# Hybrid attention, pooling and GLA step: another order and other places for the output stage's chunks, and the prompt's attention output by tokens

**Trace summary.** The page is one execution under the profiler, slowest core; times in us unless marked ns, Lnnn a source line. Parts: engine busy times, 40 slices in busy tenths (PEclk is TensorE's granted clock), DMA queues, the critical chain, the costliest instruction groups (busy, mean ns, idle before and its releaser), DMA issues.

```text
span 818.7 us, 10228 instructions; the slowest of 8 cores (814.9 to 818.7 us)
## 1 busy us (share of the span) xinstructions
PE 794.3 (97%) x4400; PEld 559.9 (68%) x4400; DVE 485.8 (59%) x388; ACT 422.5 (52%) x367; POOL 31.2 (4%) x49
## 2 busy tenths in 40 slices
PE   5999999999999999999999999999999999999995
PEld 5999989888889778964435666666666665555553
DVE  4773343524333415321266888888888887777785
ACT  5832233414234316232138767777777675666665
POOL 0020000011000110101000000000000000000001
PEclk9999999999999999999999999999999999999998
DMA  8864456365532556999879999999999999999993
GB/s 261 290 194 156 155 180 218 118 212 144 168 107 91 170 170 191 340 285 325 278 238 341 343 345 339 327 341 345 347 327 343 339 347 338 331 341 345 344 327 108
DMA packets 34766, 215.15 MB, mean 263 GB/s; under 512 B 4962, under 2 KB 5012, under 8 KB 15634
## 3 DMA queue, kind: packets, MB, share of 16 engines
q1 hardware_dynamic: 32210, 204.26, 75.1%
q0 software_dynamic: 2224, 9.70, 3.9%
q10 hardware_dynamic: 288, 0.55, 0.3%
HBM read 212.73 MB, written 1.78 MB: 262 GB/s over the span
## 4 chain that ended last, share of the span: by engine, by line
PE 76%; DMA 18%; ACT 3%; DVE 2%; issue 0%; SPq 0%; DVEq 0%; ACTq 0%
PE psum L616 18%; PE psum L618 17%; PE psum L617 17%; PE psum L690 9%; DMA w_raw<-in_w_gate 4%; DMA tab<-in_w_down 4%; DMA general<-in_w_gate 4%; DMA gla_late<-in_w_gate 4%; PE psum L624 4%; PE psum L652 2%; PE psum L631 2%; ACT w_hi L584 1%; DVE w_lo L589 1%; PE psum L861 1%; DMA w_raw<-in_w 1%; PE psum L1156 1%
## 5 line engine op out<-in xcount | busy, mean ns | idle before, releaser
L589 DVE TENSOR_TENSOR w_lo_in<-w_raw,w_hi_in 128x1536 fp32r<-128x1536 f32 (+3 forms) x56 | 92.9, 1666 | 149.7 <-ACT w_hi_in L584 149.4
L584 ACT ACTIVATE w_hi_in<-w_raw 128x1536 fp32r<-128x1536 f32 (+3 forms) x56 | 78.1, 1403 | 139.5 <-PE psum L618 75.8
L616 PE MATMUL psum<-w_hi_in,inputs_split 128*128 128x384 f32 (+4 forms) x432 | 148.6, 344 | 0.0
L617 PE MATMUL psum<-w_hi_in,inputs_split 128*128 128x384 f32 (+4 forms) x432 | 144.5, 335 | 0.0
L618 PE MATMUL psum<-w_lo_in,inputs_split 128*128 128x384 f32 (+4 forms) x432 | 144.4, 335 | 0.0
L616 PEld LDWEIGHTS psum<-w_hi_in,inputs_split 128*128 128x128 f32 (+2 forms) x432 | 76.3, 177 | 19.6 <-issue 17.0
L616 PE MATMUL psum<-w_hi,h_high_part 128*72 128x512 f32 x220 | 87.1, 396 | 1.4 <-DVE w_lo L589 1.3
L618 PE MATMUL psum<-w_lo,h_high_part 128*72 128x512 f32 x220 | 86.6, 394 | 0.0
L617 PE MATMUL psum<-w_hi,h_low_part 128*72 128x512 f32 x220 | 86.5, 393 | 0.0
L618 PEld LDWEIGHTS psum<-w_lo_in,inputs_split 128*128 128x128 f32 (+2 forms) x432 | 76.3, 177 | 2.9
L617 PEld LDWEIGHTS psum<-w_hi_in,inputs_split 128*128 128x128 f32 (+2 forms) x432 | 76.4, 177 | 2.8
(11 more groups left out here) (294 smaller groups left out, 1184.7 us busy)
## 6 DMA issues: line engine op xcount, KB each, us to landing
w_raw<-in_w SPq DMA_DIRECT2D x46, 768.0 KB, 6.7
general<-in_w_gate SPq DMA_DIRECT2D x15, 1024.0 KB, 21.8
general<-in_w_up SPq DMA_DIRECT2D x12, 1024.0 KB, 24.9
general<-in_w_down SPq DMA_DIRECT2D x11, 1024.0 KB, 29.9
w_raw_low_place<-in_w_down SPq DMA_DIRECT2D x9, 1024.0 KB, 33.1
w_raw_high_place<-in_w_up SPq DMA_DIRECT2D x7, 1024.0 KB, 33.8
w_raw_high_place<-in_w_down SPq DMA_DIRECT2D x7, 1024.0 KB, 24.1
w_raw<-in_w_gate SPq DMA_DIRECT2D x6, 1024.0 KB, 26.7
```

The costliest lines, as they stand in the source:

```text
L584: act.activation(w_hi[split_slot(i)][:, x], raw[raw_slot(i)][:, x], ACT.Copy).then_inc(whi_done, 1)
L589: dve.tensor_tensor(w_lo[split_slot(i)][:, x], raw[raw_slot(i)][:, x], w_hi[split_slot(i)][:, x].bitcast(F32), ALU.subtract).then_inc(wlo_ ...
L616: pe.matmul(out, a_hi_, b_hi_, start=first, stop=False, skip_group_check=True)
L617: pe.matmul(out, a_lo_, b_hi_, start=False, stop=False, skip_group_check=True)
```

**Timings so far.**

| | before |
|---|---|
| median of 3 executions | 821.02 us |
| lowest, highest | 819.44, 883.63 us |
| the profiled execution, its time | 820.85 us |
| span of its slowest core (all cores 814.9 to 818.7) | 818.7 us |
| PE busy | 794.3 us, 97% |
| DVE busy | 485.8 us, 59% |
| ACT busy | 422.5 us, 52% |
| DMA | 215.15 MB, mean 263 GB/s |
| chain of waits, by engine | PE 76%, DMA 18%, ACT 3%, DVE 2% |

**Computes.**

```python
h = rmsnorm(x, norm1_g)
qa, ka, va, ub, qc, kc, vc, rc, ga = split(h @ w_in)            # w_in 2048 x 7184
out_a = dilated window attention of qa, ka, va                   # 6 heads x 128
out_b = pooled means of ub, one 128 x 128 map per group, scaled  # 512
g = log_sigmoid(ga @ w_gate2 + b_gate) / 16
# GLA, 4 heads, d_k 96, d_v 192, per chunk of 32 tokens:
b = cumsum(gc); qe = qc * exp(b); ke = kc * exp(-b)
A = where(tril, qe @ ke.T, 0.0)
o = A @ vc + qe @ S
S = exp(bl) * S + (kc * exp(bl - b)).T @ vc
out_c = rmsnorm(o) * gla_norm_g * silu(rc)                       # 768
mix = concat([out_a, out_b, out_c])                              # 2048
x = x + mix @ w_o                                                # 2048 x 2048
h2 = rmsnorm(x, norm2_g)
x = x + (silu(h2 @ w_gate) * (h2 @ w_up)) @ w_down               # 2048 x 5632, twice, and back
y = rmsnorm(x, final_norm_g)
```

**Modification.** The six products per pair of heads of the prompt's attention output swap their operands: the probabilities (64 columns of one head) are the weights, the values move, and the output has tokens on partitions, two heads in the two halves of one bank; three transposes bring it back. In the output stage the first two chunks come ahead of the suffix sums; the prefix products go by tiles between other work instead of by heads in one block; the score products of the own block write bank 3; every chunk moves one place forward against the GLA steps. The chunks' places are dealt anew, and so are the order in which places are reused by the FFN, the order of the loads and the points at which the first three FFN chunks may be split.

```diff
@@ -165,10 +165,10 @@
 IN_AT = (0, 4 * BW, 4 * BW + 4 * (CK + RANK))
 IN_W = (4 * BW, 4 * (CK + RANK), 4 * BW)
 RING = sum(IN_W)
-RAW_O = (20, 13, 5, 6, 10, 14, 15, 16, 17, 18, 19, 4, 12, 3, 7, 8)
-RAW_FF = (11, 6, 10, 21, 9, 22, 4, 20, 13, 5, 12, 3, 7, 8)
-
-SPLIT_AFTER = (6, 8, 10)
+RAW_O = (20, 13, 5, 6, 10, 12, 7, 8, 14, 15, 16, 17, 18, 19, 4, 3)
+RAW_FF = (6, 11, 10, 12, 7, 21, 9, 8, 22, 20, 13, 4, 3, 5)
+
+SPLIT_AFTER = (9, 11, 13)
 
 
 def raw_slot(i):
@@ -306,6 +306,7 @@
         key_pieces = [cring[:, 0, 0:PIECE], cring[:, 1, 0:PIECE], p_a[:, 0:2, :].rearrange("p j t -> p (j t)")[:, 0:PIECE],
                       area(PIECE, base=HA * TA + 5 * DA + HA * MINE + HA * GROUP + PIECE)]
         q_tok = p_d[:, 0:DA]
+        o_tok = p_a[:, 1, 0:HA * OWN]
 
         kc = area(5, CK + RANK, base=0)
         vc = area(5, CV)
@@ -735,8 +736,8 @@
             for i in range(AT["vc0", 2], N_IN - 5):
                 load(sp, i)
 
-            for i in (N_IN + 4, N_IN + 12, N_IN - 5, N_IN + 1, N_IN - 4, N_IN - 3, N_IN - 2, N_IN + 2, N_IN + 3, N_IN - 1, N_IN + 14, N_IN + 15,
-                      N_IN + 5, N_IN + 6, N_IN + 11, N_IN + 13, *range(N_IN + 7, N_IN + 11), *range(N_FFN0, N_CHUNKS)):
+            for i in (N_IN + 4, N_IN + 5, N_IN - 5, N_IN + 1, N_IN - 4, N_IN - 3, N_IN - 2, N_IN + 2, N_IN + 3, N_IN - 1, N_IN + 6, N_IN + 7,
+                      N_IN + 8, N_IN + 9, N_IN + 14, N_IN + 15, *range(N_IN + 10, N_IN + 14), *range(N_FFN0, N_CHUNKS)):
                 load(sp, i)
             sp.wait_ge(wlo_done, split_done(before(raw_slot, N_CHUNKS)))
             sp.dma_start(gf[0:MINE, :], bass.AP(gain_f.tensor, gain_f.offset, [[0, MINE], [1, D]])).then_inc(gf_in, 16)
@@ -893,11 +894,18 @@
                 if j == 0:
                     pe.wait_ge(v_ev, 8)
                     pe.wait_ge(pa_m, 6)
-                for s in range(2):
-                    h = 2 * j + s
-                    for t in range(4):
-                        mm = pe.matmul(psum[:, 4, OWN * h:OWN * h + OWN], vt[:, t, P * h:P * h + P],
-                                       pT[:, P * t + OWN * s:P * t + OWN * s + OWN], start=t == 0, stop=t == 3)
+                for t in range(4):
+                    for s in range(2):
+                        h = 2 * j + s
+                        mm = pe.matmul(psum[OWN * s:OWN * s + OWN, 4, P * j:P * j + P], pT[:, P * t + OWN * s:P * t + OWN * s + OWN],
+                                       vt[:, t, P * h:P * h + P], start=t == 0, stop=t == 3, skip_group_check=True)
+                mm.then_inc(pa_o, 1)
+
+            def prompt_out_turn():
+
+                pe.wait_ge(pa_c, 4)
+                for j in range(3):
+                    mm = pe.transpose(psum[:, 5, P * j:P * j + P], o_tok[:, P * j:P * j + P], ident)
                 mm.then_inc(pa_o, 1)
 
             def decode_turn():
@@ -982,6 +990,7 @@
             by_tokens(pe, "kc", 3, TILES, ALL, None, {0: third_turn, 4: lambda: prompt_out(2)})
             by_tokens(pe, "u", 3, U_T, (3,))
             by_tokens(pe, "u2", 3, U_T, (3,), c0=BW)
+            prompt_out_turn()
 
             def GLA_FREE(scaled, whole):
 
@@ -1135,46 +1144,56 @@
                     row_pair(pe, N_IN + k, 1, mix_whole[:, k, :], False, k == KT - 1).then_inc(w_used, 1)
 
 
+            def prefix_state(t):
+
+                pe.wait_ge(kp_done, t + 1)
+                n = PRE_ROWS[t]
+                for h in range(HC):
+                    mm = pe.matmul(head(6, h)[0:DK], kc[0:n, t, DK * h:DK * h + DK], vc[0:n, t, DV * h:DV * h + DV],
+                                   start=t == 0 and h % 2 == 0, stop=t == 3, skip_group_check=True)
+                if t == 3:
+                    mm.then_inc(s_mm, 1)
+
+            pe.wait_ge(vc_ev, 8)
+            o_chunks(0)
+            o_chunks(1)
             pe.wait_ge(g_done, 3)
             pe.wait_ge(a_done, 2)
             pe.wait_ge(z_ev, 5)
             suffix_sums(0, 5)
             suffix_sums(1, 4)
-            pe.wait_ge(vc_ev, 8)
-            o_chunks(0)
+            o_chunks(2)
+            pe.wait_ge(vc_ev, 10)
+            pe.wait_ge(dec_ev, 5)
             next_sums(2, 5)
+            prefix_state(0)
             next_sums(3, 4)
-            o_chunks(1)
+            prefix_state(1)
             own_sums()
-            pe.wait_ge(vc_ev, 10)
-
-            pe.wait_ge(dec_ev, 5)
-            pe.wait_ge(kp_done, 4)
-            for h in range(HC):
-                for t in range(4):
-                    n = PRE_ROWS[t]
-                    mm = pe.matmul(head(6, h)[0:DK], kc[0:n, t, DK * h:DK * h + DK], vc[0:n, t, DV * h:DV * h + DV], start=t == 0, stop=t == 3)
-            mm.then_inc(s_mm, 1)
+            o_chunks(3)
+            prefix_state(2)
+            prefix_state(3)
             own_turn()
-            o_chunks(2)
+            o_chunks(4)
 
             pe.wait_ge(t_ev, 1)
             pe.wait_ge(qk_ev, 2)
+            pe.wait_ge(own_ev, 3)
             for h in range(HC):
-                mm = pe.matmul(psum[0:MINE, 4, MINE * h:MINE * h + MINE], qkT[0:DK, 1, h, :], qkT[0:DK, 0, h, :], start=True, stop=True)
+                mm = pe.matmul(psum[0:MINE, 3, MINE * h:MINE * h + MINE], qkT[0:DK, 1, h, :], qkT[0:DK, 0, h, :], start=True, stop=True)
             mm.then_inc(am_mm, 1)
-            o_chunks(3)
-            pe.wait_ge(am_done, 1)
             chunk_products(0, 4)
-            o_chunks(4)
+            o_chunks(5)
             pe.wait_ge(s_ev, HC)
             pe.wait_ge(s0_ev, 2)
             chunk_products(1, 4)
             chunk_products(2, 6)
-            o_chunks(5)
+            pe.wait_ge(pl_sc, 1)
+            o_chunks(6)
 
             pe.wait_ge(s_ev, 2 * HC)
             pe.wait_ge(gla_in, 32)
+            pe.wait_ge(am_done, 1)
             for h in range(HC):
                 pe.matmul(head(4, h)[0:MINE], am[0:MINE, h, :], vc[0:MINE, 4, DV * h:DV * h + DV], start=h % 2 == 0, stop=False, skip_group_check=True)
             for c in range(3):
@@ -1183,8 +1202,7 @@
                 for h in range(HC):
                     mm = pe.matmul(head(4, h)[r], qkT[0:DK, 0, h, r], state[0:DK, DV * h:DV * h + DV], start=False, stop=True, skip_group_check=True)
             mm.then_inc(o_mm, 1)
-            pe.wait_ge(pl_sc, 1)
-            o_chunks(6, 7)
+            o_chunks(7)
             o_chunks_back(8)
             pe.wait_ge(o_on, HC)
             pe.wait_ge(s_ev, 3 * HC)
@@ -1373,10 +1391,12 @@
             split_high(act, AT["vc0", 0])
             scaled_decode("kc", kc[OWN:MINE, 4], ALL[4], OWN, CK + RANK)
             act.wait_ge(pa_o, 3)
-            act.activation(mix_whole[:, 0:HA, 0:OWN], psum[:, 4, 0:HA * OWN].rearrange("p (h t) -> p h t", h=HA), ACT.Copy).then_inc(a_done, 1)
+            act.activation(o_tok, psum[:, 4, 0:HA * OWN], ACT.Copy).then_inc(pa_c, 1)
             split_high(act, AT["vc0", 1])
             act.wait_ge(w_used, END["u2"])
             scaled(u_tok[0:MINE_U, :], 3, MINE_U, DB, U_SCALE, own_ev)
+            act.wait_ge(pa_o, 4)
+            act.activation(mix_whole[:, 0:HA, 0:OWN], psum[:, 5, 0:HA * OWN].rearrange("p (h t) -> p h t", h=HA), ACT.Copy).then_inc(a_done, 1)
             split_high(act, AT["vc0", 2])
             act.wait_ge(d_t, 1)
             w = HG * DEC
@@ -1457,9 +1477,11 @@
             act.activation(small[0:MINE, 8:12], small[0:MINE, 8:12], ACT.Sqrt, bias=eps_c[0:MINE], scale=1.0 / DV).then_inc(o_rms, 1)
             act.wait_ge(o_tr, 1)
             act.activation(mix_whole[:, MIX_C:KT, :], psum[:, 6, 0:HA * MINE].rearrange("p (m t) -> p m t", m=HA), ACT.Copy).then_inc(c_done, 1)
-            split_high(act, N_FFN0 + 2)
+            split_high(act, N_FFN0 + 1)
 
             for q in range(4):
+                if q == 2:
+                    split_high(act, N_FFN0 + 2)
                 act.wait_ge(n2, q + 1)
                 act.activation(h2_hi[:, 4 * q:4 * q + 4, :], h2[:, 4 * q:4 * q + 4, :], ACT.Copy).then_inc(h2h, 1)
             split_high(act, N_FFN0 + 4)
@@ -1699,7 +1721,7 @@
             dve.wait_ge(am_mm, 1)
             dve.wait_ge(am_z, 1)
             dve.copy_predicated(am[0:MINE], C("upto_own", MINE).bitcast(I32).unsqueeze(1).to_broadcast([MINE, HC, MINE]),
-                                psum[0:MINE, 4, 0:HC * MINE].rearrange("p (h t) -> p h t", h=HC)).then_inc(am_done, 1)
+                                psum[0:MINE, 3, 0:HC * MINE].rearrange("p (h t) -> p h t", h=HC)).then_inc(am_done, 1)
 
             def head(bank, h):
                 return psum[0:DK, bank + h // 2, DV * (h % 2):DV * (h % 2) + DV]
@@ -1728,7 +1750,7 @@
                 x = slice(DV * h, DV * h + DV)
                 dve.scalar_tensor_tensor(out=oc[0:MINE, x], in0=gla_out(h), scalar=small[0:MINE, 8 + h:9 + h], in1=rc[0:MINE, x],
                                          op0=ALU.mult, op1=ALU.mult).then_inc(o_on, 1)
-            split_low(dve, N_FFN0 + 2)
+            split_low(dve, N_FFN0 + 1)
 
             dve.wait_ge(res_in, 16)
```

(31 more changed lines are left out.)

**Estimate beforehand.** The prediction took TensorE to bound the output stage and the FFN, with weights running close behind in the FFN. Its sum was 821.0 - 4.5 - 1.3 + 0.5 = 815.7 us, range 811 to 820.5.

**Outcome.** The kernel needs nearly the same time, 0.41% less.

| | before | after |
|---|---|---|
| median | 820.11 us | 816.67 us |
| ratio, 95% interval | | 0.9959 (0.9943 to 0.9974) |
| the profiled execution | 820.85 us | 814.98 us |
| span of the slowest core (all cores) | 818.7 (814.9 to 818.7) us | 812.5 (810.3 to 812.5) us |

The change takes 3.4 us away, between 2.1 and 4.7 by the interval. It lies within 2%. The profiled pair differs by 5.9 us, so the traces show somewhat more than the medians do.

The account below looks back on a forecast made before the run.

Parts of the forecast that it names:

- Order and placing can't shorten an output stage in which TensorE is never idle: Output stage, 410 to 428 us: TensorE is busy for all 18.00 us, so only less work or less waiting later helps.
- The attention output saves 1.6 us and gives 0.3 back, 1.3 in all: Prompt's attention output: each pair of heads falls from 1.73 to 1.2 us, 1.6 saved in three, less 0.3 for new transposes.
- my estimate of 1.2: Attention output: estimated us per pair of heads with 64 probability columns as weights and two heads side by side, against 1.73.
- From 410 to 428 us the DMA can bring 2.0 MB more, two chunks, 6 us of transfer: Output stage: weights called for sooner raise the DMA from 227 towards 339 GB/s over 18 us, 2.0 MB or 6 us.
- What TensorE lacks is its idle time from 600 to 800 us, 4.5 us, and most of it goes: Late FFN: idle of 1.90 and 2.63 us is the lack; the 6 us of transfer exceeds it, so 4.5 us were subtracted.
- The later splits cost 0.5 us at the FFN's start: At 446 us: first three FFN chunks split after output chunks 9, 11, 13, delaying normalized quarters on VectorE, some 0.5 us more.
- The way to slower that I named: FFN's start: later splits on ScalarE and VectorE hold TensorE 3 us or more while sooner weights yield nothing: 824 us.

**Why the prediction was right in direction and in its range, and where its sizes missed.**

The main cause of the gain is that FFN weights are called for earlier, while the output stage still runs, and that TensorE then lacks fewer of them late in the FFN. With half of w_down (the last FFN weight) left out, so that weights are in plenty, the kernel before took 811.57 us and the changed one 811.22; with all weights, on the same chip, 823.42 and 817.92. Of 5.5 us, 5.2 are weights by these medians. By the spans of single cores, which are less coarse, TensorE's own part is nearer to 0.8 us than to 0.35. The change was measured twice: 3.4 us (0.9943 to 0.9974) in the first runs and 5.5 us (0.9914 to 0.9945) in the later ones.

*The forecast was 815.7 us, 5.3 us less, in a range of 811 to 820.5.* Measured were 816.67 us, 3.4 us less (2.1 to 4.7), so the time lies in the range and the 5.3 us do not lie in the interval; the second comparison gave 5.5. The steps of the prediction, by the traces (where no core is named, a number is the mean of eight cores):

*Order and placing can't shorten an output stage in which TensorE is never idle.* So it was but for 0.3 us: 68.1 us before, 67.8 after.

*The attention output saves 1.6 us and gives 0.3 back, 1.3 in all.* The stretch from the first prompt scores to the output stage fell from 149.6 to 148.4 us, and it fell by the same amount when the attention was changed alone. The products of one pair of heads went from 1.73 to 1.02 us, below my estimate of 1.2, which rested on no measured row. But 2.1 us saved in three pairs became 1.1: the transposes of the probabilities behind the first two pairs went from 0.44 to 0.59 us, 0.3 in all, and from the start of the three new transposes to the next product 0.57 us pass. The two misses, 0.5 us more saved and 0.7 more given back, nearly cancel. The Trainium skill, "TensorEngine Tiling (Array Packing)", section "Theoretical Speedup", gives up to 2 times for a side of 64 or less. The pair here became 1.7 times faster, within that, but the swap also cut a weight load from 192 to 137 ns and doubled the columns that move, so the 1.7 is not the tiling's alone.

*From 410 to 428 us the DMA can bring 2.0 MB more, two chunks, 6 us of transfer.* This was sized too large. On the slowest core the rate there went from 227 to 287 GB/s, not to 339, because the loads behind the twelfth FFN chunk wait for the splits of the first FFN chunks, which the change moved back; and from 428 to 447 us it fell from 336 to 306. Summed from 380 to 447 us, 1.3 MB more came on the slowest core and 1.5 MB as the mean of eight, 4.4 us at 339 GB/s. That is what the FFN lost less for want of weights, 4.4 us; with 0.4 us more at its start it became 4.0 us shorter. The new places alone, in the kernel before, brought the same 1.5 MB and took 824.3 us against 827.0 (five and sixteen executions with every core at a clock of 0.99 or more). The Trainium skill, "HBM Reference", section "Specifications (TRN2)", gives each of two cores that share a memory about 358 GB/s; with all eight streaming, the stretches of 100 us and more in which the DMA of the kernel before was busy throughout show 334 to 343, 4 to 7% less, and it is the measured rate that counts here. That the order of reuse can cost still more was shown with the old order put into the new kernel: 4.8 MB less by 447 us than the whole change brings, 836.33 us where the kernel before took 828.03 (1.0087 times), and an FFN of 394.5 us, 13.8 more than with the new places alone in the same set.

*What TensorE lacks is its idle time from 600 to 800 us, 4.5 us, and most of it goes.* The failed step is taking shown idle time as the whole of the lack. The FFN took 379.7 us before the change and 371.3 with weights in plenty, so 8.4 us were lost where TensorE's idle time showed 4.6 (5.4 in the FFN less 0.8 at its start, which stays with weights in plenty). The change took 4.4 of the 8.4 away, and 2.4 of the 4.6. On the slowest core, from which the 4.5 us were read, a further 1.6 us went in 3.4 us at half of the clock behind a wait of 1.90 us. That the term came out near 4.5 us is luck: the lack was larger than thought, and the lead in weights smaller. The Trainium skill, "Perfetto Trace Analysis", section "Identifying the Most-Contended Engine", warns that matmul busy time is no good measure of how close TensorE is to its limit, as matmuls are pipelined; these traces agree, with 8.4 us lost and 4.6 shown.

*The later splits cost 0.5 us at the FFN's start.* Idle time there went from 0.84 to 1.07 us, 0.2 more, but with weights in plenty the whole FFN is 0.4 us longer with the change (371.7 against 371.3 us), so the 0.5 was nearly right. The way to slower that I named, a stall of 3 us at that border, didn't come.

What stays open: why the first comparison gave 3.4 us and the second 5.5. The kernel before took 820.1, 827.0 and 823.4 us in three sets (the 827.0 over executions with every core at a clock of 0.99 or more), while with w_down cut it took 812.8 and 811.6 in two of them. So what differs between the sets seems to be the supply of weights. The traces point the same way: from 447 to 600 us, with the DMA always busy, the mean of eight cores is 342 and 340 GB/s in the first pair, 336 to 338 in three kernels measured beside the 827.0, and 338 in the change measured beside the 823.4. One per cent of 340 us of streaming is 3.4 us. A gain that consists of weights may vary with that, which was not tested by itself. Nor was the change without its new places, so whether the new order of TensorE's work in the output stage adds anything beyond its 0.3 us is not shown; the lead in weights comes whole with the places.

**What to carry to other kernels.**

Where a compute stage with a slack memory queue stands ahead of a stage that is nearly memory-bound, count the bytes that the queue brings by the border and compare only those: here 1.5 MB more, 4.4 us of transfer, took 4.4 us of missing weights away, and nothing that TensorE did in between mattered as much. A load queue that issues in order stands still for its slowest place (18.3 us for one place with the old order of reuse in the new kernel), so places should be reused in the order in which they come free. To learn what missing data costs, cut the data and keep the instructions; don't read it from idle time.

**What the hardware showed that was not expected.**

The shown idle time of TensorE is well below what it loses. In the new kernel with the old order of reuse put back, 50 us late in the FFN have 198 products and 3.1 us of idle; 50 us without a wait have 220 to 224. At 226 ns each (100 us with 442 products), 22 products are 5.0 us, so 1.9 us of stalls are hidden in time counted as busy. Where they hide is seen in that kernel's list of products (start us, us):

```profile
603.33 0.39 PE L618 MATMUL psum<-w_hi_more,h_low_part 128*72 128x512 f32 x1
603.56 0.40 PE L619 MATMUL psum<-w_lo_more,h_high_part 128*72 128x512 f32 x1
604.02 0.45 PE L617 MATMUL psum<-w_hi,h_high_part 128*72 128x512 f32 x1
```

A product is drawn 0.39 us long, but the next one starts 0.23 us behind it. The last of these comes 0.46 us behind, 0.23 us late, and only 0.06 us of that is drawn as idle. So each wait hides up to 0.16 us, and one shorter than that is not seen at all.

A wait can cost more than its own length: on the slowest core of the kernel before, the granted clock fell to half for 3.4 us, 1 us after a wait of 1.90 us ended, while TensorE was busy. On one core of the new kernel with the old order of reuse it fell to half for as long at the end of a wait of 2.4 us. On a third core, in the kernel with the attention changed alone, it did not behind a wait of 1.9 us, so no rule is shown.

The same kernel before differed by 0.8% between sets of runs (820.1 to 827.0 us), and with 36 half chunks of w_down not loaded by 0.15% (811.6 to 812.8 us).
